# Token rows of an expert by indirect transfer and eight turns in place of sixteen picking products, and down weights in runs of 8192 bytes, in a two-layer decoder trunk

## The chip, the core and the metric

The kernel runs on one core of one Trainium2 chip. Five engines work side by side: TensorE (PE; its weight loads are listed as PEld), VectorE (DVE), ScalarE (ACT), GpSimd (POOL) and SyncE (SP), which here issues nearly all transfers. Each engine takes its instructions in order and waits on semaphores for the others; sixteen DMA engines move the data. The metric is the time of one execution on the device, in microseconds (us).

## The reference, cut to what matters

A batch of 256 tokens of 1024 values passes through two layers: an even one (a convolution mixer beside a gated MLP, then a dense SwiGLU) and an odd one (attention in a window, then a top-2-of-8 mixture of experts), and a final norm. The change lies in the mixture of experts:

```python
logits = jnp.dot(xf, router_w, preferred_element_type=jnp.float32)
top_vals, top_idx = lax.top_k(logits, TOP_K)            # 2 of 8 experts for each token
gates = jax.nn.softmax(top_vals, axis=-1)
...
x_rows = xf[row_token].reshape(n_blocks, MOE_BLOCK, D)   # rows of tokens, sorted by expert
def expert_block(args):
    xb, e = args
    return (jax.nn.silu(xb @ wg[e]) * (xb @ wu[e])) @ wd[e]
...
y = jnp.zeros((N, D), xn.dtype).at[row_token].add(y_rows * row_gate[:, None].astype(xn.dtype))
```

Everything is in 32 bits. `wg` and `wu` of an expert are 1024 x 3584, `wd` is 3584 x 1024, so that the eight experts have 352 MB of weights, all of which are read once.

## The kernel before, in words

**Precision.** TensorE works on fp32r values. Each operand is split into a high part (ScalarE rounds it, L667 for the expert weights) and a low part (VectorE subtracts, L1081), and a product is the sum of three (high x high, high x low, low x high).

**Pieces.** Weights come in pieces of 1 MB (128 partitions x 2048 values) into a ring of 14 slots. An expert has EP = 42 pieces, in seven passes j of six: two of gate weights, two of up weights, two of down weights. SP's queue issues a piece when the piece 14 before it has been used (`expert_load`, L456); the semaphore `piece_used` is TensorE's mark for this. ScalarE writes its copies into six slots of its own and waits for the same mark, six pieces back. A gate or up piece is 4 x 128 rows of 512 values (runs of 2048 bytes); a down piece is two groups of 128 rows of 1024 values, of which partition p takes row p of each (runs of 4096 bytes, L467).

**Blocks.** A block is one expert with up to 128 seats for its tokens. The first block is expert 0; the other seven are ordered by how many tokens they have, so that blocks 1, 3, 5 and 7 are *narrow*: at most 64 seats. There the high and the low part of the tokens stand side by side in the 128 columns of TensorE's weights, two products do in place of three, and the two halves are added by a product with a fixed matrix (`fold_halves`, L1836).

**Gather.** For block b VectorE makes `pick`, a matrix of ones and zeros of tokens x seats (`make_pick`, L1299, in pass 4 of the block before). At the end of the block before, TensorE multiplies the token rows `xn` by `pick`, 8 x 2 products (`gather`, L1800), so that the tokens of the block arrive in two banks of PSUM already turned (values x seats); ScalarE and VectorE split them into `gT_hi` and `gT_lo` (L751, L1315, L1318). Seats without a token get zeros.

**A pass.** TensorE (`expert_block`, L1897): gate products; the turn of the hidden activations of the pass before (`transpose_hidden`, L1877, four turns); in pass 4 the turn of `pick` and the product that gives each seat its gate value (`turn_pick`, L1889); up products; in passes 0 to 3 the scatter of the block before; down products of the pass before. At the end of a block follow the turn of pass 6, the gather for the next block, and the last down products. VectorE (L1337) in the same pass: subtractions, the low part of the turned activations (`hidden_lo`, L1321), more subtractions, the product of gate and up halves (`e_a`, L1362), the addition of scattered rows. At the end of a block it first subtracts the first pieces of the next block (three behind a wide block, two behind a narrow one, L1372 to L1374), then makes the last low part and the parts of the gathered tokens.

**Before the experts.** ScalarE scales the token rows in two tiles (`scale_tokens`, L727); POOL makes small constants at the start and masks for the attention and has nothing to do after that.

A second set of eight blocks runs when an expert has more tokens than seats; with these inputs it does not run.

Of the kernel before, what the change touches and what calls it, by code (L numbers as in the profile page):

```python
# [18 lines left out]
F32 = mybir.dt.float32  # L19
# [6 lines left out]
P = 128  # L26
# [83 lines left out]
def build(nc, x, positions, final_norm_g, ev_norm1_g, ev_w_in, ev_conv_w, ev_ln_g, ev_ln_b,  # L110
# [61 lines left out]
    iota_s = sb("iota_s", [P, P])  # L172
    cmax_f = sb("cmax_f", [P, 1])
# [104 lines left out]
    gate_col = sb("gate_col", [P, TT])  # L278
    pickT = sb("pickT", [P, T], F32R)
    gate_slot = sb("gate_slot", [P, 1])  # L280
# [45 lines left out]
    gT_whole_ready = sem("gT_whole_ready")  # L326
    halves_in, halves_done, fold_ready = sem("halves_in"), sem("halves_done"), sem("fold_ready")


    x_v = x[0].rearrange("(a p) d -> p a d", p=P)  # L330
    out_v = out[0].rearrange("(a p) d -> p a d", p=P)
# [85 lines left out]

    norm_gains = (ev_norm1_g[0], ev_norm2_g[0], od_norm1_g[0], od_norm2_g[0], final_norm_g)
# [9 lines left out]
    def _(sp):  # L428
# [72 lines left out]
        with sp.If(most > P):  # L501
            with sp.Fori(0, NE) as b:
# [9 lines left out]
    def _(pool):  # L512
# [9 lines left out]

        nc.gpsimd.iota(expert_at[:], pattern=[[1, NE]], base=0, channel_multiplier=0,
# [13 lines left out]
        for k in range(RH):  # L537
# [10 lines left out]
                                base=0, pattern=[[0, 2], [-1, P]], channel_multiplier=1).then_inc(pool_const, 1)  # L548


    @block.scalar
    def _(act):
# [212 lines left out]
        def expert_block(b, narrow, follows):  # L765
# [31 lines left out]
            for half in range(2):  # L797
                if half == 0 and follows is None:
                    act.wait_ge(y_half, 1 if b[2] == NE - 1 else 2)
                else:  # L800
                    act.wait_ge(piece_used, count(b, EP, FRONT + EP))
                nc.scalar.activation(ey_hi[:, N * half:N * half + N], bank[4 + half][:], ACT.Copy,
                                     scale=gate_slot[:, 0:1]).then_inc(ey_hi_ready, 1)
# [48 lines left out]
    def _(dve):  # L852
# [380 lines left out]
        dve.wait_ge(pool_narrow, 1 + 2 * NE)  # L1233
# [16 lines left out]
        def weigh_experts():  # L1250
# [9 lines left out]
            nc.vector.tensor_copy(gate_col[:], gate_e[:, :, 0])  # L1260
# [38 lines left out]
        def make_pick(b, narrow):  # L1299
# [3 lines left out]
            nc.vector.tensor_copy(gate_col[:], gate_of[:, :, bass.ds(blk, 1)].rearrange("p a o -> p (a o)"))  # L1303
# [33 lines left out]
        def expert_block(b, n, narrow, follows, first=False):  # L1337
# [3 lines left out]
            for j in range(EU):  # L1341
# [39 lines left out]
            for half in range(2):  # L1381
                dve.wait_ge(ey_hi_ready, count(n, 2, 3 + half))
                c = slice(N * half, N * half + N)
                nc.vector.scalar_tensor_tensor(out=ey_lo[:, c], in0=bank[4 + half][:], scalar=gate_slot[:, 0:1],
# [57 lines left out]
    def _(pe):  # L1442
# [365 lines left out]

        def both_halves(dst, w, t, start, stop):
# [79 lines left out]
        def turn_pick(b):  # L1889

            for a in range(TT):
                nc.tensor.transpose(bank[7][:, P * a:P * a + P], pick[:, a, :], ident[:])
            for a in range(TT):
                ins = mm(bank[7][:, T:T + 1], pick[:, a, :], gate_col[:, a:a + 1], start=a == 0, stop=a == TT - 1)
            ins.then_inc(pick_t, 1)

        def expert_block(b, n, narrow, follows):  # L1897

            nb = narrow_place(b)
            for j in range(EU):  # L1900
# [17 lines left out]
                if j < 2:  # L1918
                    pe.wait_ge(ey_hi_ready, count(n, 2, j + 1))
                    pe.wait_ge(ey_lo_ready, count(n, 2, j + 1))  # L1920
                if j < 4:
# [35 lines left out]
        with pe.If(most > P):  # L1957
            pe.wait_ge(pick_ready, NE * TT + TT)
            gather()
# [26 lines left out]
```

## Time and profile before

| what | value |
|---|---|
| time, median of three runs | 1301.81 us (1301.46 to 1303.23) |
| profiled execution | 1299.76 us, its span 1298.0 us |
| granted TensorE clock | 0.997 of full speed (2.4 GHz) |
| TensorE busy | 1271.6 us, 98% |
| VectorE busy | 1088.6 us, 84% |
| ScalarE busy | 882.0 us, 68% |
| POOL busy | 7.0 us, 1% |
| transfers | 419.20 MB, 323 GB/s on average, 393 to 396 in most of the second half |
| chain that ended last | PE 74%, DVE 22%; of it the gather (L1804) 2% |

The span is the time between the first and the last instruction of the profiled execution. The chain is followed back from the last instruction: at each step to what released it. Matmuls are pipelined, so that the busy time of TensorE is not the time at its peak: an instruction of 0.40 us starts every 0.23 us. A matmul of fp32 has two records, a turn has one.

### The profile page before, as it was taken

What the parts mean: (1) busy time and instruction counts of PE and PEld (TensorE: products, weight loads), DVE (VectorE), ACT (ScalarE), POOL (GpSimd) and SP (SyncE); (2) the same over time, 40 slices, a digit from 0 to 9 for tenths busy, and PEclk for the clock granted to TensorE, in tenths of its full rate; (3) what the DMA queues carried; (4) which work ended last, traced back from release to release, by engine and by line L of the source; (5) the groups of instructions that cost most, each with busy time, mean ns of one, the idle gap of its engine ahead of it and who ended that gap; (6) DMA issues with size and microseconds to landing.
All of it is one profiled execution on the core that took longest, in us unless ns stands there. A gap on an engine that the chain in (4) does not pass through costs nothing.

```text
span 1298.0 us, 16615 instructions
## 1 busy us (share of the span) xinstructions
PE 1271.6 (98%) x6534; PEld 1040.1 (80%) x6538; DVE 1088.6 (84%) x971; ACT 882.0 (68%) x777; POOL 7.0 (1%) x43
## 2 busy tenths in 40 slices
PE   8999999999999999999999999999999999999995
PEld 6989999988887888677888776888877688887774
DVE  6786555567869997999988799998889999888996
ACT  5354443354447777888777789876778887677884
POOL 0001000000000000000000000000000000000000
PEclk9999999999999999999999999999999999999998
DMA  9757555554059999999999999999999999999991
GB/s 326 259 163 246 181 182 191 195 182 159 1 197 394 394 395 354 388 394 394 394 394 395 386 395 393 394 394 394 394 383 395 395 393 393 393 393 382 394 396 73
DMA packets 194277, 419.20 MB, mean 323 GB/s; under 512 B 8592, under 2 KB 40848, under 8 KB 194192
## 3 DMA queue, kind: packets, MB, share of 16 engines
q1 hardware_dynamic: 193184, 415.83, 86.6%
q10 hardware_dynamic: 1008, 2.24, 0.5%
q8 instruction: 54, 0.88, 0.3%
q14 instruction: 31, 0.25, 0.1%
HBM read 416.99 MB, written 1.05 MB: 322 GB/s over the span
## 4 chain that ended last, share of the span: by engine, by line
PE 74%; DVE 22%; issue 1%; ACT 1%; DMA 1%; SPq 0%; DVEq 0%; ACTq 0%
PE bank L1450 58%; DVE low L1081 18%; PE bank L1812 7%; PE bank L1804 2%; PE bank L1880 1%; PE bank L1825 1%; DVE e_a L1362 1%; PE bank L1495 1%; DVE h L1335 1%; DMA ring<-in_ev_w_in 1%; PE bank L1678 1%; DVE eT_hi L1325 1%; PE bank L1839 1%; PE bank L1699 0%; PE bank L1886 0%
## 5 line engine op out<-in xcount | busy, mean ns | idle before, releaser
L1081 DVE TENSOR_TENSOR low<-ring,w_hi 128x2048 fp32r<-128x2048 f32 x336 | 729.7, 2210 | 57.0 <-ACT w_hi L667 56.4
L667 ACT CAST w_hi<-ring 128x2048 fp32r<-128x2048 f32 x336 | 613.8, 1849 | 116.3 <-PE bank L1450 98.8
L1450 PE MATMUL bank<-w_hi,gT_hi 128*128 128x512 f32 x448 | 179.3, 400 | 1.0 <-DVE gT_lo L1318 1.0
L1450 PE MATMUL bank<-w_hi,gT_lo 128*128 128x512 f32 x448 | 176.7, 394 | 0.0
L1450 PE MATMUL bank<-low,gT_hi 128*128 128x512 f32 x448 | 176.6, 394 | 0.0
L1812 PE MATMUL bank<-w_hi,gT_hi 128*128 128x512 f32 x400 | 159.7, 399 | 0.0
L1812 PE MATMUL bank<-low,gT_hi 128*128 128x512 f32 x400 | 157.6, 394 | 0.0
L867 DVE TENSOR_TENSOR low<-ring,w_hi 128x2048 fp32r<-128x2048 f32 x55 | 124.7, 2286 | 16.4 <-ACT w_hi L565 16.2
L1450 PE MATMUL bank<-xT_hi,w_hi 128*128 128x256 f32 x448 | 125.6, 280 | 0.0
L1450 PE MATMUL bank<-xT_hi,low 128*128 128x256 f32 x448 | 125.4, 280 | 0.0
L1450 PE MATMUL bank<-xT_lo,w_hi 128*128 128x256 f32 x448 | 125.3, 280 | 0.0
L565 ACT CAST w_hi<-ring 128x2048 fp32r<-128x2048 f32 x55 | 102.2, 1905 | 6.4 <-DMA ring<-in_ev_w_in 3.6
L1450 PEld LDWEIGHTS bank<-low,gT_hi 128*128 128x128 f32 x448 | 84.1, 188 | 20.5
L1450 PEld LDWEIGHTS bank<-w_hi,gT_hi 128*128 128x128 f32 x448 | 84.1, 188 | 20.2 <-DVE gT_lo L1318 1.2
L1450 PEld LDWEIGHTS bank<-w_hi,gT_lo 128*128 128x128 f32 x448 | 84.2, 188 | 19.0
L1812 PE MATMUL bank<-w_hi,eT_hi 128*128 128x512 f32 x224 | 89.3, 399 | 3.3 <-DVE eT_hi L1325 3.3
L1450 PE MATMUL bank<-w_hi,eT_hi 128*128 128x512 f32 x224 | 89.1, 398 | 0.2 <-DVE eT_lo L1328 0.2
L1812 PEld LDWEIGHTS bank<-w_hi,gT_hi 128*128 128x128 f32 x400 | 75.2, 188 | 16.8
L1812 PEld LDWEIGHTS bank<-low,gT_hi 128*128 128x128 f32 x400 | 75.1, 188 | 16.8
L1450 PE MATMUL bank<-w_hi,eT_lo 128*128 128x512 f32 x224 | 88.4, 395 | 0.0
L1812 PE MATMUL bank<-low,eT_hi 128*128 128x512 f32 x224 | 88.1, 393 | 0.0
L1450 PE MATMUL bank<-low,eT_hi 128*128 128x512 f32 x224 | 88.1, 393 | 0.0
(278 smaller groups left out, 1742.0 us busy)
## 6 DMA issues: line engine op xcount, KB each, us to landing
ring<-in_od_exp_wg SPq DMA_DIRECT2D x112, 1024.0 KB, 13.7
ring<-in_od_exp_wu SPq DMA_DIRECT2D x112, 1024.0 KB, 13.9
ring<-in_od_exp_wd SPq DMA_DIRECT2D x112, 1024.0 KB, 13.7
ring<-in_ev_ffn_wg SPq DMA_DIRECT2D x11, 1024.0 KB, 5.1
ring<-in_ev_ffn_wu SPq DMA_DIRECT2D x11, 1024.0 KB, 5.2
ring<-in_ev_ffn_wd SPq DMA_DIRECT2D x11, 1024.0 KB, 4.9
ring<-in_ev_w_in SPq DMA_DIRECT2D x9, 1024.0 KB, 11.8
ring<-in_od_w_qkv SPq DMA_DIRECT2D x5, 1024.0 KB, 5.1
```

Source lines behind the costliest of these rows:

```text
L565: nc.scalar.copy(w_hi[:, p % SPLITS, :], ring_a[p % RING_A][:]).then_inc(hi_ready, 1)
L667: nc.scalar.copy(w_hi[:, (FRONT + q) % SPLITS, c], ring[q % RING][:, c]).then_inc(hi_ready, 1)
L867: nc.vector.tensor_tensor(low_a[p % RING_A][:], ring_a[p % RING_A][:], w_hi[:, p % SPLITS, :].bitcast(F32), ALU.subtract).then_inc(lo_read ...
L1081: nc.vector.tensor_tensor(low[q % RING][:, c], ring[q % RING][:, c], w_hi[:, (FRONT + q) % SPLITS, c].bitcast(F32), ALU.subtract).then_inc ...
L1325: nc.vector.tensor_tensor(eT_hi[:, :, HALF:P], src[:, :, 0:HALF], eT_hi[:, :, 0:HALF].bitcast(F32), ALU.subtract).then_inc(eT_lo_ready, 1)
L1335: nc.vector.tensor_tensor(hs, hs, dst_bank[:], ALU.add).then_inc(e_added, 1)
L1362: nc.vector.tensor_tensor(e_a[:], e_a[:], bank[2 * (j % 2) + 1][:], ALU.mult).then_inc(e_act, 1)
L1450: ins = mm(dst, fixed, moving, start=start and i == 0, stop=stop and i == 2)
L1495: ins = mm(dst[:, T * c:T * c + T], w[:, k, P * c:P * c + P], t[:, k, :], start=half + c + k + i == 0, stop=k == KT - 1 and i == 2, skip_g ...
L1678: ins = mm(s[:, w * j:w * j + w], qT[:, hq // 2, P * a:P * a + P], kT[:, hq // QPK, hq % 2, 0:w], start=False, stop=j == n - 1)
L1804: ins = mm(bank[2 + k // 4][:, P * (k % 4):P * (k % 4) + P], xn[:, a, P * k:P * k + P], pick[:, a, :], start=a == 0, stop=a == TT - 1)
L1812: ins = mm(dst, t, w[i], start=start and i == 0, stop=stop and i == 1)
```

## The change

What is done otherwise:

- The scaled token rows are stored to a table in HBM (`token_rows`, one row of zeros and 256 rows), in two transfers that POOL issues as each tile is ready.
- For blocks 1 to 7 POOL issues an indirect transfer: row numbers in `row_of` (one per seat, 0 for an empty seat) name the rows of the table that land in `xn[:, 1, :]`, 64 or 128 rows of 4 KB. TensorE then turns the rows, eight turns, into the same banks as before (`turn_rows`).
- The row numbers come from the two products that gave the gate value of each seat: they now have two columns (gate and token number + 1, `gate_col`), and for blocks 1 to 7 they move from pass 4 of the block itself to pass 5 of the block before (`locate`). VectorE copies both columns out there. The gate of a block therefore has two places, by turns.
- A down piece gives partition p the rows 2p and 2p + 1 of its 256 rows: one run of 8192 bytes. The order of the hidden units changes with it, so the turn of the activations reads every second column.

```diff
-                    src, nk = src.rearrange("o (k p) n -> p (o k) n", p=P), 2
+                    src, nk = src.rearrange("o (p k) n -> p (o k) n", p=P), 2
...
+        pool.dma_start(token_rows[0:1, :].rearrange("o (p n) -> (o p) n", n=HALF),
+                       ident[HALF:HALF + D // HALF, 0:HALF]).then_inc(zero_stored, 16)
+        for a in range(TT):
+            pool.wait_ge(xs_ready, a + 1)
+            pool.dma_start(token_rows[1 + P * a:1 + P * a + P, :], xn[:, a, :]).then_inc(tokens_stored[a], 16)
...
+        for b in range(1, NE):
+            w = HALF if b in NARROW else P
+            pool.wait_ge(row_ready, b)
+            pool.wait_ge(gathered, 2 * b)
+            nc.gpsimd.indirect_dma_start(xn[0:w, 1, :], None, token_rows[:, :],
+                                         bass.IndirectOffsetOnAxis(row_of[0:w, 0:1], 0)).then_inc(rows_landed[b], 16)
...
-                    nc.vector.tensor_copy(gate_slot[:], bank[7][:, T:T + 1])
+                    if not by_rows(b):
+                        nc.vector.tensor_copy(gate_of_slots(b), bank[7][:, T:T + 1])
...
+                if j == 5 and by_rows(later(b)):
+                    dve.wait_ge(located, later(b)[2])
+                    nc.vector.tensor_copy(gate_of_slots(later(b)), bank[7][:, 0:1])
+                    nc.vector.tensor_copy(row_of[:], bank[7][:, 1:2]).then_inc(row_ready, 1)
...
+        def locate(b):
+
+            for a in range(TT):
+                ins = mm(bank[7][:, 0:2], pick[:, a, :], gate_col[:, a, :], start=a == 0, stop=a == TT - 1)
+            ins.then_inc(located, 1)
+
+        def turn_rows(b, narrow):
+
+            w = HALF if narrow else P
+            pe.wait_ge(rows_landed[b[2]], 16)
+            for k in range(KT):
+                ins = nc.tensor.transpose(bank[2 + k // 4][:, P * (k % 4):P * (k % 4) + w], xn[0:w, 1, P * k:P * k + P],
+                                          ident[0:w, 0:w])
+                if k % 4 == 3:
+                    ins.then_inc(gathered, 1)
...
-                ins = nc.tensor.transpose(bank[6][:, P * k:P * k + P], e_a[:, P * k:P * k + P], ident[:])
+                units = e_a[:, 2 * P * (k // 2):2 * P * (k // 2 + 1)].rearrange("s (u i) -> s i u", i=2)[:, k % 2, :]
+                ins = nc.tensor.transpose(bank[6][:, P * k:P * k + P], units, ident[:])
...
+                if j == 5 and by_rows(later(b)):
+                    pe.wait_ge(pickT_ready, count(b, 1, 1))
+                    pe.wait_ge(pick_ready, count(b, TT, 2 * TT))
+                    locate(later(b))
...
-                pe.wait_ge(pick_ready, count(b, TT, 2 * TT))
-                gather()
+                if by_rows(later(b)):
+                    turn_rows(later(b), follows == "narrow")
+                else:
+                    pe.wait_ge(pick_ready, count(b, TT, 2 * TT))
+                    gather()
```

How the instructions stand is shown at three places; the semaphores that an instruction waits for are in brackets.

TensorE at the end of the first block, before: the turn of the activations, the gather, the first of the last down products.

```order
L1450 MATMUL bank<-low,eT_hi 128x512
L1880 MATMUL bank<-ident,e_a 128x128 [waits e_act]
L1880 MATMUL bank<-ident,e_a 128x128 x3
L1804 MATMUL bank<-pick,xn 128x128 [waits pick_ready]
L1804 MATMUL bank<-pick,xn 128x128 x15
L1450 MATMUL bank<-w_hi,eT_hi 128x512 [waits lo_ready,eT_lo_ready]
```

The same place now:

```order
L1491 MATMUL bank<-low,eT_hi 128x512
L1938 MATMUL bank<-ident,e_a 128x128 [waits e_act]
L1938 MATMUL bank<-ident,e_a 128x128 x3
L1861 MATMUL bank<-ident,xn 128x64 [waits rows_landed1]
L1861 MATMUL bank<-ident,xn 128x64 x7
L1491 MATMUL bank<-w_hi,eT_hi 128x512 [waits lo_ready,eT_lo_ready]
```

Sixteen products that waited for VectorE's `pick` have become eight turns that wait for a transfer; the down products behind them wait for the low part of the activations as before.

VectorE in passes 4 and 5 of the first narrow block, before:

```order
L1362 TENSOR_TENSOR e_a<-e_a,bank 128x512 [waits halves_done,e_silu]
L1367 COPY gate_slot<-bank 128x1 [waits pick_t]
L1368 CAST pickT<-bank 128x256
L1303 COPY gate_col<-gate_of 128x2
L1306 TENSOR_SCALAR pick<-iota_s,slot_of 128x128 x2
L1081 TENSOR_TENSOR low<-ring,w_hi 128x1024 [waits hi_ready]
L1081 TENSOR_TENSOR low<-ring,w_hi 128x2048 [waits hi_ready] x3
L1325 TENSOR_TENSOR eT_hi<-bank,eT_hi 128x4x64 [waits eT_hi_ready]
L1081 TENSOR_TENSOR low<-ring,w_hi 128x2048 [waits hi_ready] x2
L1362 TENSOR_TENSOR e_a<-e_a,bank 128x512 [waits halves_done,e_silu]
L1081 TENSOR_TENSOR low<-ring,w_hi 128x2048 [waits hi_ready] x4
```

And now:

```order
L1398 TENSOR_TENSOR e_a<-e_a,bank 128x512 [waits halves_done,e_silu]
L1405 CAST pickT<-bank 128x256 [waits pick_t]
L1339 COPY gate_col<-gate_of 128x2
L1342 TENSOR_SCALAR pick<-iota_s,slot_of 128x128 x2
L1116 TENSOR_TENSOR low<-ring,w_hi 128x1024 [waits hi_ready]
L1116 TENSOR_TENSOR low<-ring,w_hi 128x2048 [waits hi_ready] x3
L1361 TENSOR_TENSOR eT_hi<-bank,eT_hi 128x4x64 [waits eT_hi_ready]
L1116 TENSOR_TENSOR low<-ring,w_hi 128x2048 [waits hi_ready] x2
L1398 TENSOR_TENSOR e_a<-e_a,bank 128x512 [waits halves_done,e_silu]
L1410 COPY gate_slot<-bank 128x1 [waits located]
L1411 CAST row_of<-bank 128x1
L1116 TENSOR_TENSOR low<-ring,w_hi 128x2048 [waits hi_ready] x4
```

The copy of the gate has moved from pass 4 to behind the product of pass 5, and the copy of the row numbers stands behind it, ahead of four subtractions.

POOL, whose list ended with the masks, now goes on with these transfers:

```order
L570 DMA token_rows<-ident 16x64 [waits pool_const]
L574 DMA token_rows<-xn 128x1024 [waits xs_ready] x2
L582 DMA xn<-token_rows,row_of 64x1024 [waits row_ready,tokens_stored1,gathered,tokens_stored0,zero_stored]
L582 DMA xn<-token_rows,row_of 128x1024 [waits gathered,row_ready]
L582 DMA xn<-token_rows,row_of 64x1024 [waits gathered,row_ready]
```

The last two kinds go on by turns until there are seven; each waits for VectorE's copy of the row numbers and for the turns of the block before.

## Rows read from the trace of the kernel before

**Rows 1.** The page's first line.

```profile
span 1298.0 us, 16615 instructions
```

**Rows 2.** Stretches from gather to gather: length, busy times, granted clock, transfer share, GB/s.

```profile
504.07:604.27 100.20, 99.49 (x435) 73.34 (x434) 95.06 (x68) 87.19 (x76) 0.00 (x0) 1.00 1.01 380
604.27:728.94 124.67, 124.67 (x572) 101.58 (x571) 112.08 (x72) 89.72 (x61) 0.00 (x0) 1.00 1.04 394
728.94:829.13 100.19, 99.48 (x434) 73.36 (x433) 95.05 (x68) 87.13 (x76) 0.00 (x0) 1.00 1.04 392
```

**Rows 3.** The chain in order of time: start, length, what.

```profile
503.80 0.44 PE bank L1880 x4
504.23 3.57 PE bank L1804 x32
...
576.67 0.07 DVE gate_slot L1367
...
590.60 8.81 DVE low L1081 x4
```

**Rows 4.** Instructions in order of time at the end of the first (wide) block.

```profile
498.93 6.69 DVE L1081 TENSOR_TENSOR low<-ring,w_hi 128x2048 fp32r<-128x2048 f32 x3
...
505.53 0.68 DVE L1328 TENSOR_TENSOR eT_lo<-bank,eT_hi 128x512 fp32r<-128x512 f32 x1
...
507.56 0.48 PE L1450 MATMUL bank<-w_hi,eT_hi 128*128 128x512 f32 x1
```

**Rows 5.** The same at the end of the second (narrow) block.

```profile
602.86 4.49 DVE L1081 TENSOR_TENSOR low<-ring,w_hi 128x2048 fp32r<-128x2048 f32 x2
...
607.26 0.42 DVE L1325 TENSOR_TENSOR eT_hi<-bank,eT_hi 128x256 fp32r<-128x256 f32 x1
...
607.76 0.48 PE L1812 MATMUL bank<-w_hi,eT_hi 128*128 128x512 f32 x1
```

**Rows 6.** Weight loads: of the turns (least, middle, most ns), of a product (mean ns).

```profile
L1880 PEld LDWEIGHTS bank<-ident,e_a x224: 137/140/148, 403.3 to 1278.2; 128*128 128x128 f32 x112
...
L1450 PEld LDWEIGHTS bank<-low,gT_hi 128*128 128x128 f32 x448 | 84.1, 188 | 20.5
```

**Rows 7.** Transfers in two stretches of 4 us: down pieces alone, gate and up pieces alone.

```profile
DMA packets 424, 1.64 MB, mean 410 GB/s; under 512 B 24, under 2 KB 24, under 8 KB 424
...
DMA packets 779, 1.55 MB, mean 388 GB/s; under 512 B 22, under 2 KB 22, under 8 KB 779
```

**Rows 8.** One load in the third block: its issue, us to landing, ScalarE's reads around it.

```profile
598.95 2.53 SPq L470 DMA_DIRECT2D ring<-in_od_exp_wu  x1
...
ring<-in_od_exp_wu SPq DMA_DIRECT2D x1, 1024.0 KB, 14.7
...
613.29 3.73 ACT L667 CAST w_hi<-ring 128x2048 fp32r<-128x2048 f32 x2
```

**Rows 9.** ScalarE ahead of the first block, and the stretch's busy times and transfers.

```profile
369.13 1.14 ACT L730 ACTIVATE xn<-xn,rstd 128x1024 f32<-128x1024 f32 x1
...
375.99 1.90 ACT L667 CAST w_hi<-ring 128x2048 fp32r<-128x2048 f32 x1 [2.58 <-DMA ring<-in_od_exp_wu]
377.80 0.63 ACT L718 ACTIVATE e_a<-h 128x512 f32<-128x512 f32 x1
...
366.00:372.00 6.00, 6.00 (x38) 5.23 (x36) 2.31 (x8) 3.76 (x6) 0.00 (x0) 1.00 0.00 0
```

**Rows 10.** Waits: who for whom, us in total, times, longest.

```profile
ACT w_hi L667 <- DMA ring<-in_od_exp_wu: 2.6, 1, 2.6
```

**Rows 11.** VectorE's product of pass 5 in the third (wide) block; POOL's longest instruction.

```profile
707.63 0.68 DVE L1362 TENSOR_TENSOR e_a<-e_a,bank 128x512 f32<-128x512 f32 x1
...
14.46 1.16 POOL L529 TENSOR_SCALAR_AFFINE_SELECT sp_w<-sp_w 128x512 f32<-128x512 f32 x1 [11.74 <-DMA sp_w<-in_ev_spatial_w]
```

More of the change, by code:

```diff
@@ L172, in build @@
     iota_s = sb("iota_s", [P, P])
+    row_at = sb("row_at", [P, TT])
     cmax_f = sb("cmax_f", [P, 1])
@@ L277, in build @@
     pick = sb("pick", [P, TT, P])
-    gate_col = sb("gate_col", [P, TT])
+    gate_col = sb("gate_col", [P, TT, 2])
+    row_of = sb("row_of", [P, 1], U32)
     pickT = sb("pickT", [P, T], F32R)
-    gate_slot = sb("gate_slot", [P, 1])
+    gate_slot = sb("gate_slot", [P, 2])
     bank = [ctx.enter_context(nc.psum_tensor(f"bank{i}", [P, N], F32)) for i in range(8)]
@@ L326, in build @@
     gT_whole_ready = sem("gT_whole_ready")
+    zero_stored, tokens_stored = sem("zero_stored"), [sem(f"tokens_stored{a}") for a in range(TT)]
+    located, row_ready, restored = sem("located"), sem("row_ready"), sem("restored")
+    rows_landed = [sem(f"rows_landed{b}") for b in range(NE)]
     halves_in, halves_done, fold_ready = sem("halves_in"), sem("halves_done"), sem("fold_ready")
     x_v = x[0].rearrange("(a p) d -> p a d", p=P)
+    token_rows = nc.dram_tensor("token_rows", (1 + T, D), F32).ap()
     out_v = out[0].rearrange("(a p) d -> p a d", p=P)
@@ L416, in place, with gate_of_slots, by_rows @@
         return first if var is None else var * step + first
+    def gate_of_slots(b):
+        i = b[2] % 2 if b[0] is None else 0
+        return gate_slot[:, i:i + 1]
+    def by_rows(b):
+        return b[0] is None and 0 < b[2] < NE
     norm_gains = (ev_norm1_g[0], ev_norm2_g[0], od_norm1_g[0], od_norm2_g[0], final_norm_g)
@@ L501, in _ @@
         with sp.If(most > P):
+            sp.wait_ge(gathered, 2 * NE)
+            sp.dma_start(xn[:, 1, :], token_rows[1 + P:1 + T, :]).then_inc(restored, 16)
             with sp.Fori(0, NE) as b:
@@ L521, in _ @@
                        allow_small_or_imprecise_dtypes=True).then_inc(pool_const, 1)
+        nc.gpsimd.iota(row_at[:], pattern=[[P, TT]], base=1, channel_multiplier=1,
+                       allow_small_or_imprecise_dtypes=True).then_inc(pool_narrow, 1)
         nc.gpsimd.iota(expert_at[:], pattern=[[1, NE]], base=0, channel_multiplier=0,
@@ L1232, in _ @@
         dve.wait_ge(ld_gain[1], 16 * 2)
-        dve.wait_ge(pool_narrow, 1 + 2 * NE)
+        dve.wait_ge(pool_narrow, 2 + 2 * NE)
         for half in range(2):
@@ L1259, in weigh_experts @@
                                                     in1=gate_e[:, a, :], op0=ALU.mult, op1=ALU.add))
-            nc.vector.tensor_copy(gate_col[:], gate_e[:, :, 0])
+            nc.vector.tensor_copy(gate_col[:, :, 0], gate_e[:, :, 0])
+            nc.vector.tensor_copy(gate_col[:, :, 1], row_at[:])
         def rank_experts():
@@ L1302, in make_pick @@
             blk = place(b)
-            nc.vector.tensor_copy(gate_col[:], gate_of[:, :, bass.ds(blk, 1)].rearrange("p a o -> p (a o)"))
+            nc.vector.tensor_copy(gate_col[:, :, 0], gate_of[:, :, bass.ds(blk, 1)].rearrange("p a o -> p (a o)"))
             for a in range(TT):
@@ L1383, in expert_block @@
                 c = slice(N * half, N * half + N)
-                nc.vector.scalar_tensor_tensor(out=ey_lo[:, c], in0=bank[4 + half][:], scalar=gate_slot[:, 0:1],
+                nc.vector.scalar_tensor_tensor(out=ey_lo[:, c], in0=bank[4 + half][:], scalar=gate_of_slots(b),
                                                in1=ey_hi[:, c].bitcast(F32), op0=ALU.mult,
@@ L1807, in gather @@
                     ins.then_inc(gathered, 1)
+        def locate(b):
+            for a in range(TT):
+                ins = mm(bank[7][:, 0:2], pick[:, a, :], gate_col[:, a, :], start=a == 0, stop=a == TT - 1)
[8 more added lines that the diff above has]
+                    ins.then_inc(gathered, 1)
         def both_halves(dst, w, t, start, stop):
@@ L1891, in turn_pick @@
             for a in range(TT):
-                nc.tensor.transpose(bank[7][:, P * a:P * a + P], pick[:, a, :], ident[:])
-            for a in range(TT):
-                ins = mm(bank[7][:, T:T + 1], pick[:, a, :], gate_col[:, a:a + 1], start=a == 0, stop=a == TT - 1)
+                ins = nc.tensor.transpose(bank[7][:, P * a:P * a + P], pick[:, a, :], ident[:])
+            if not by_rows(b):
+                for a in range(TT):
+                    ins = mm(bank[7][:, T:T + 1], pick[:, a, :], gate_col[:, a, 0:1], start=a == 0, stop=a == TT - 1)
             ins.then_inc(pick_t, 1)
@@ L1920, in expert_block @@
                     pe.wait_ge(ey_lo_ready, count(n, 2, j + 1))
+                if j == 0 and by_rows(b):
+                    pe.wait_ge(row_ready, b[2])
                 if j < 4:
@@ L1958, in _ @@
             pe.wait_ge(pick_ready, NE * TT + TT)
+            pe.wait_ge(restored, 16)
             gather()
```

5 lines of the change are left out of this document (4 added, 1 removed).

## The prediction

> **What bounds the kernel now.** I read the page's span first [rows 1], then the busy table by stretches, then the chain of waits across two borders between experts, then single instructions at these borders. Most of the run is eight expert blocks of 42 weight pieces each, by turns wide (128 seats) and narrow (64 seats). The stretches show the rhythm [rows 2]: from one gather to the next a narrow block takes 100.2 us, a wide one 124.67, and the next narrow one 100.19, so a pair takes 224.87. TensorE is busy all through a wide block; a narrow one is VectorE's, whose chain is the subtraction L1081, four at a time for 8.81 us [rows 3]. The transfers are close behind both: 394 GB/s in the wide block and 392 in the narrow one, at a share of 1.04. A pair is therefore three races at once: TensorE in one half, VectorE in the other, and the weights over both. Yet ScalarE, which reads each piece first, waited for a piece once, for 2.6 us [rows 10].
>
> How near the weights are is read at one piece: the load issued at 598.95 lands 14.7 us later, at 613.65; ScalarE reads it in the second copy of the pair that starts at 613.29, so at 613.29 + 3.73 - 1.91 = 615.1 [rows 8]. The margin is 1.4 us, at the end of a narrow block's debt, the narrowest place I found.
>
> **The change part by part.** First the gather. Its 32 matmul records stand 3.57 us in the chain; four turns of the same size stand 0.44 [rows 3], so eight turns are 0.88. TensorE is through 2.7 us earlier at each of seven borders, 18.8 us if nothing else were late. Something is. The next instructions are the last down products, which wait for the low half of the turned activations, and VectorE makes it only after subtractions of the next block that stand ahead of it in its order. Behind a wide block: three subtractions from 498.93, then the low half from 505.53 to 506.21; the products start at 507.56 [rows 4]. With the turns TensorE is ready at 504.23 + 0.88 = 505.1 and then waits until 506.2: 1.35 us gained, not 2.7. Behind a narrow block: two subtractions from 602.86, the low half from 607.26 to 607.68; the products start at 607.76 [rows 5]. There 0.08 us is gained and TensorE stands some 2.5 us instead. The borders repeat to a hundredth (pairs of 224.87, rows 2), so the sum is 4 x 1.35 + 3 x 0.08 = 5.6 us. Behind a wide border everything is paced by TensorE's use marks, so the shift carries into VectorE's chain.
>
> The two products that find the gate move from pass 4 to pass 5 with a second column: nothing. VectorE waits for them behind the value product of pass 5, which TensorE issues later still, so the added wait is free. The added copy of the row numbers stands in VectorE's chain: the like copy of the gate is 0.07 us there [rows 3], on the path in three narrow blocks: 0.2 us lost.
>
> The rows. POOL issues their transfer when VectorE has copied the row numbers, behind pass 5. In a narrow block this is at 590.6 [rows 3]; the turns must be done by 607.68, so they must start by 606.8: a cover of 16.2 us. In a wide block VectorE is there at 708.3 [rows 11], and the border comes at 728.94 [rows 2]: over 20 us. The trace has no transfer by row numbers; the nearest row is a weight piece of twice the size, 14.7 us with all that is queued ahead of it [rows 8]. Cost between nothing and the rival below; I take nothing, since the cover is longer than the row.
>
> The store of the token rows. ScalarE ends the first tile at 370.3; the transfers stand idle (0 GB/s from 366 to 372) until the fourth weight piece, for which ScalarE waits until 375.99; behind it in its queue is the square at 377.80 that leads to the routing of the second tile [rows 9]. The first store (512 KB, 1.28 us at 410 GB/s, rows 7) falls partly into the idle time and partly beside that piece. Between 0 and 1.28 us, 2.6 if stores go at half rate, and no gain is possible; I take 0.9, as POOL's start is likely to use up most of the idle time. The second store follows when the second tile is scaled, and has its part in the 0.5 us below.
>
> The runs of 8192 bytes. A stretch with down pieces alone has 424 packets for 1.64 MB and 410 GB/s, one with gate and up pieces alone 779 for 1.55 MB and 388 [rows 7]: a 1.049 MB piece is 2.557 us at 4096 bytes and 2.703 at 2048. 256 packets fewer save 0.146 us, so 128 fewer should save 0.073, and 28 down pieces in a pair 2.0 us. Bounds: nothing, or as much again as the halving before (0.146, 4.1 us a pair); I take 2.0. It is worth only what it does for the margin: a pair needs 56 x 2.703 + 28 x 2.557 = 222.9 us of transfer now; less 2.0, and 192 rows of 4 KB more (0.79 MB, 1.9 us), it needs 222.8. Compute will need 224.87 - 1.43 + 0.07 = 223.5. The weights still keep ahead, by less; at the narrow place 1.28 us go to the 128 rows and about 0.85 come back. For lateness of single pieces I charge 0.5 us in all.
>
> The Trainium skill has a rule that speaks against the runs: in "DMA: Bandwidth & Descriptors", section SWDGE vs HWDGE vs iDMA, a packet is preferably of 4096 bytes or less. By it a down piece would get no faster, and the second rival's time would come out; the step from 2048 to 4096 in the rows doesn't reach far enough to test it.
>
> The stride of two. 224 turns of the activations read every second value as weights; that load is 140 ns now, beside 188 for a product's load [rows 6]. No row of the trace shows a stride in a TensorE operand. Below nothing there is no reason; above, a doubling to 280 ns. I take nothing, the row that is nearest being the same turn. The Trainium skill says the same from another side ("SBUF — State Buffer", Door 1: lines of 16 bytes are read at full rate when two accesses fall into each), which no row here shows.
>
> **Sum.** -5.6 + 0.2 + 0.9 + 0.5 = -4.0 us. The profiled execution had a span of 1298.0 and took 1299.76, 2.05 below the median of the runs; against it 1295.8, against the median of 1301.81 it is 1297.8.
>
> **The rivals.** *Rows late (slower).* The rows could wait behind the weights already queued and POOL could wait for VectorE. Price: 14.7 us as a queued weight piece, 1.28 for 512 KB, 2.23 for one subtraction (6.69 for three, rows 4), 1.16 for POOL's own work (its longest row, rows 11): 19.4 us against a cover of 16.2. TensorE then stands 3.2 us at each of three narrow borders, 9.7 in all; the wide borders still cover it. -4.0 + 9.7 gives 1307.5. It decides the sign from a landing of 16.2 + 4.0 / 3 = 17.5 us. For it: the queue is at a share of 1.04 and VectorE is never idle in a narrow block. Against: the rows come on a queue of their own. The Trainium skill speaks on both sides: "SBUF — State Buffer", Who interferes with whom, has a GpSimd read wait for a VectorE instruction with two SBUF inputs, which L1081 is, and "DMA: Bandwidth & Descriptors", Queues, rings and completion order, has each engine take packets of the queues in turn, which would let the rows pass. No run here shows either yet.
>
> *The weights become the bound.* If a run of 8192 bytes costs what two of 4096 do, a pair needs 222.9 + 1.9 = 224.8 us of transfer against 223.5 of compute: 1.3 lost per pair, 3.5 pairs, less the margin of 1.4: 3.2 us. -4.0 + 3.2 gives 1301.0. For it: the share of 1.04. Against: the step from 2048 to 4096 paid.
>
> *POOL holds VectorE.* If building the addresses keeps VectorE from its subtraction for 1.16 us in three narrow blocks, 3.5 us are lost: 1301.3. Against: nothing in the trace shows VectorE longer beside POOL, but POOL was idle in this stage.
>
> *The stride costs.* If the load doubles, 112 turns in the wide blocks, on TensorE's path, pay 0.14 us each: 15.7 us, 1313.5.
>
> **How the numbers follow.** Forecast 0.56, its own range 1296.2 (no store cost, no late pieces, nothing for the copies) to 1299.5 (2.6 us for the store); weights the bound 0.13; POOL holds VectorE 0.08; rows late 0.15; the stride 0.06; 0.02 for something slower that I don't see. A measurement of this kernel can tell about 0.2%, 2.6 us: faster is under 1299.2, slower over 1304.4. Of the forecast 0.49 lies under 1299.2. So faster 0.49; same 0.07 + 0.13 + 0.08 = 0.28; slower 0.23. The range runs from 1295.0, a little under the likeliest one's best, to 1306.0, most of the way to the rows that come late; the stride's 0.06 and half of late rows lie beyond.
>
> **What would show it.** Turns of 0.9 us in place of 3.57 at seven borders; TensorE then idle about 1.1 us behind wide blocks and 2.5 behind narrow ones, released by VectorE's low half (right) or by the transfer of the rows (rows late). Pairs of about 223.4 us. Stretches of down pieces above 415 GB/s with half the packets. ScalarE still without waits for weights; if it waits in the third, fifth or seventh block, the weights are the bound. The turn of the activations at 0.44 us for four. Subtractions at 2.2 us also beside POOL. The forecast is wrong if TensorE waits for rows at any border, or if the pair doesn't get shorter.

## The result: 1292.0 us, over twice the forecast gain, for a reason that the forecast did not contain

The changed kernel takes 1292.01 us (median; 1290.65 to 1295.82) beside 1301.46 (1299.70 to 1303.23) of the kernel before on the same chip: a ratio of 0.9938, interval 0.9925 to 0.9952, or 9.4 us. The forecast was 1297.8 with a range from 1295.0.

The page of the changed kernel: first line, busy times, granted clock in 40 slices (before: the table of the profile, and [rows 1]).

```profile
span 1288.9 us, 16324 instructions
...
PE 1246.8 (97%) x6370; PEld 1023.1 (79%) x6370; DVE 1088.5 (84%) x979; ACT 882.2 (68%) x777; POOL 40.5 (3%) x54
...
PEclk9999999999999999999999999999999989999998
```

TensorE is busy for 24.8 us less. By the forecast's count (7 borders x 2.7) the gather accounts for 18.9 of them, most of which was to turn into idle time.

**Where the time went.** The first product of the experts starts at 379.64 in the changed kernel, at 386.12 before: 6.5 of the 9.1 us by which the span is shorter are there before any block begins. In the dense layer no instruction is changed, but its products follow each other faster. TensorE's instructions in order of time, columns start, length, what (idle time before it and what ended it in brackets); two products of the dense layer and the first of the experts, before:

```profile
199.97 0.28 PE L1450 MATMUL bank<-xT_hi,low 128*128 128x256 f32 x1
...
200.79 0.28 PE L1450 MATMUL bank<-xT_hi,w_hi 128*128 128x256 f32 x1
...
386.12 0.50 PE L1450 MATMUL bank<-w_hi,gT_hi 128*128 128x512 f32 x1 [0.96 <-DVE gT_lo L1318]
```

and after:

```profile
205.73 0.28 PE L1491 MATMUL bank<-xT_lo,w_hi 128*128 128x256 f32 x1
...
206.52 0.28 PE L1491 MATMUL bank<-xT_hi,low 128*128 128x256 f32 x1
...
379.64 0.50 PE L1491 MATMUL bank<-w_hi,gT_hi 128*128 128x512 f32 x1 [0.92 <-DVE gT_lo L1354]
```

From the first of the two dense products to the second are seven steps: 0.82 us against 0.79, so 117 against 113 ns for one product. Over some 310 products of each of the three kinds the mean from start to start is 117.3 against 113.6.

**The blocks.** Stretches from the first down product behind a border to the next one (columns and lengths as in [rows 2]), and a piece of the first:

```profile
499.71:601.37 101.66, 98.69 (x408) 72.53 (x408) 96.14 (x70) 87.86 (x76) 9.40 (x1) 0.98 1.02 389
601.37:723.67 122.30, 120.90 (x546) 99.29 (x546) 110.74 (x72) 88.77 (x61) 2.70 (x1) 1.00 1.04 396
723.67:823.65 99.98, 97.00 (x408) 71.35 (x409) 96.10 (x70) 88.11 (x76) 9.36 (x1) 1.00 1.04 397
...
945.94:1049.55 103.61, 98.80 (x409) 72.38 (x409) 96.69 (x70) 88.35 (x76) 2.75 (x1) 0.98 1.04 398
...
500.31:503.72 3.41, 3.41 (x10) 2.63 (x9) 1.23 (x2) 1.36 (x3) 0.00 (x0) 0.50 1.02 379
```

The wide block is 2.4 us shorter, more than the 1.35 of its border. The narrow blocks, which were to stay at 100.2, take 101.66, 99.98 and 103.61. In the first of them the granted clock is 0.50, the level of 1.2 GHz, for 3.41 us; before the change it never fell there. In the third it falls again, and ScalarE waits for weights.

**The first borders went as the forecast has them.** The chain in pass 5 of the second block and at the end of the third:

```profile
584.24 8.81 DVE low L1116 x4
...
716.41 6.61 DVE low L1116 x3
723.02 0.61 DVE eT_lo L1364
723.63 0.04 issue
723.67 5.84 PE bank L1491 x24
```

VectorE's low half ends TensorE's idle time behind a wide block, as predicted. At the end of the second block, a narrow one:

```profile
597.83 0.28 PE L1938 MATMUL bank<-ident,e_a 128*128 128x128 f32 x1
600.05 1.09 PE L1861 MATMUL bank<-ident,xn 128*128 128x128 f32 x8 [1.94 <-DMA xn<-token_rows,row_of]
601.37 0.50 PE L1869 MATMUL bank<-w_hi,eT_hi 128*128 128x512 f32 x1 [0.22 <-DVE eT_hi L1361]
...
600.90 0.42 DVE L1361 TENSOR_TENSOR eT_hi<-bank,eT_hi 128x256 fp32r<-128x256 f32 x1
```

Here the rows came late, but the wait lies inside the one for the low half: the products start at 601.37 because VectorE ends eT_hi's low part at 601.32, and that does not depend on the rows.

### The profile page after: what moved, and what is told of

Its sections match the earlier page's. It is cut to its first block, busy times and chain, and to the rows that moved or that the text cites. A ratio compares the mean times of both kernels' runs of the same rounds, so it can differ in the third digit from the quotient of the medians.

```text
span 1288.9 us, 16324 instructions
## 1 busy us (share of the span) xinstructions
PE 1246.8 (97%) x6370; PEld 1023.1 (79%) x6370; DVE 1088.5 (84%) x979; ACT 882.2 (68%) x777; POOL 40.5 (3%) x54
## 4 chain that ended last, share of the span: by engine, by line
PE 67%; DVE 26%; DMA 3%; issue 2%; ACT 2%; SPq 0%; DVEq 0%; ACTq 0%
PE bank L1491 54%; DVE low L1116 20%; PE bank L1869 6%; DMA ring<-in_od_exp_wu 2%; PE bank L1938 1%; DVE e_a L1398 1%; DVE low L902 1%; DVE h L1371 1%; PE bank L1536 1%; PE bank L1882 1%; DMA ring<-in_ev_w_in 1%; PE bank L1719 1%; DVE eT_hi L1361 1%; ACT w_hi L702 1%; PE bank L1740 1%
## 5 line engine op out<-in xcount | busy, mean ns | idle before, releaser
L902 DVE TENSOR_TENSOR low<-ring,w_hi 128x2048 fp32r<-128x2048 f32 x55 | 124.8, 2286 | 15.7 <-ACT w_hi L600 15.5
L1869 PE MATMUL bank<-low,eT_hi 128*128 128x512 f32 x224 | 90.1, 402 | 0.0
L1491 PE MATMUL bank<-low,eT_hi 128*128 128x512 f32 x224 | 89.2, 398 | 0.0
L1869 PEld LDWEIGHTS bank<-w_hi,gT_hi 128*128 128x128 f32 x400 | 75.5, 189 | 15.8
## 6 DMA issues: line engine op xcount, KB each, us to landing
ring<-in_od_exp_wd SPq DMA_DIRECT2D x112, 1024.0 KB, 13.8
```

The source lines that it names most:

```text
L902: nc.vector.tensor_tensor(low_a[p % RING_A][:], ring_a[p % RING_A][:], w_hi[:, p % SPLITS, :].bitcast(F32), ALU.subtract).then_inc(lo_read ...
L1491: ins = mm(dst, fixed, moving, start=start and i == 0, stop=stop and i == 2)
```

## The experiments

### Where the tiles lie

The diff adds a tile, `row_at`, 8 bytes per partition, in the middle of the list of tiles. In the built programs it takes 32 bytes, and the tiles that stand behind it move by 32: the turned tokens `xT_hi` from byte 150560 to 150592, and likewise half of the ring, the tokens and activations of the experts. 150560 leaves 32 when divided by 128, 150592 leaves 64.

**pad_only**: the kernel before, and

```diff
     iota_s = sb("iota_s", [P, P])
+    pad = sb("pad", [P, 8])
```

> The kernel before with one unused tile of 32 bytes per partition behind iota_s, so that every tile allocated later (tokens and activations turned, seven of the fourteen ring slots) lies 32 bytes further, as the change's row_at makes it; no instruction is changed. Theory 1 (places): TensorE is slower when its operands start 32 bytes past a multiple of 64 than when they start at one. Then the 128x256 products of the dense layer go from 117.3 to about 113.5 ns from start to start, the experts begin about 6.5 us earlier, each later wide block is about 1.1 us shorter: about 1292, up to 1295 if weights come late. Theory 2 (the execution): the shorter products are a matter of the single execution or of where the instructions lie; then 117.3 ns and 1301.5 us.

Measured: 1290.17 us, ratio 0.9910 (0.9896 to 0.9923). Products of the dense layer at 113.6 ns, the experts begin at 379.63, to a hundredth as in the changed kernel. Theory 1. Its first pair of blocks:

```profile
500.44:600.49 100.05, 99.05 (x435) 73.41 (x434) 95.92 (x68) 88.24 (x76) 0.00 (x0) 1.00 1.01 380
600.49:724.18 123.69, 123.69 (x573) 101.58 (x572) 111.06 (x71) 88.59 (x60) 0.00 (x0) 1.00 1.04 394
```

With not one instruction changed the wide block is 1.0 us shorter than in [rows 2]. An unused tile gives more than the whole change.

**change_old_places**: the changed kernel with `pad` behind `row_at`.

> The whole change with one more unused tile of 32 bytes behind row_at, so that the tiles lie 64 bytes further than before and have their old remainder of 32. Theory 1 (places): the products are back at 117.3 ns, and what is left is the change's own: the predicted -4.0 less what the stride costs, so 1297 to 1299. Theory 2 (the change's own instructions make all of it): 1292, with products at 113.5 ns.

Measured: 1305.45 us, 1.0029 (1.0018 to 1.0039): slower than before. Products at 118.4 ns. Both theories missed the size; the tiles now leave 96 of 128, so a run with the very old addresses was needed.

**change_same_places**: `row_at` and `row_of` are allocated last, and no other tile moves.

> The whole change with row_at and row_of allocated last, so that every tile that was there before lies at exactly its old address. Theory 1 (the change by itself gains nothing): at the old remainder of 128 too, not only of 64, the first product of the dense layer is back at 117.3 ns and the wide border's gain of 1.3 us is taken back by a granted clock of 0.5 for 3.4 us behind each wide border (wide blocks about 123.4, narrow ones about 101.7): 1300 to 1304. Theory 2 (the 4 us that the run with 64 bytes more was slower came from a worse remainder): 1297 to 1298, the forecast.

Measured: 1305.54 us, 1.0028 (1.0018 to 1.0039), products at 117.3 ns. Theory 1, and worse than its range. The change itself costs 0.28%, 3.6 us. Together with the tile's 0.9910 this is 0.9910 x 1.0028 = 0.9938: the ratio of the changed kernel. That it fits to the last digit is luck, as either factor is known to about 0.001 and the changed kernel pays in another way: its clock falls less often, and its ScalarE waits for weights 25 times, 19.3 us in all, against once here.

```profile
511.18:613.01 101.83, 99.08 (x408) 72.48 (x409) 96.18 (x70) 87.85 (x76) 9.40 (x1) 0.98 1.01 383
613.01:736.61 123.60, 122.23 (x546) 99.29 (x547) 110.87 (x72) 88.81 (x62) 2.70 (x1) 1.00 1.04 396
736.61:838.42 101.81, 99.06 (x408) 72.49 (x408) 96.18 (x70) 87.83 (x76) 9.37 (x1) 0.98 1.03 395
```

The wide block gains 1.07 us, and the narrow blocks beside it lose 1.6 each, with a granted clock of 0.98: a pair takes 225.43, 0.56 more than before.

**pad_96**: as pad_only, with 96 bytes (`[P, 24]`).

> The kernel before with an unused tile of 96 bytes in the place of the 32: the turned tokens start at a multiple of 128 in place of an odd multiple of 64. Theory 1 (the multiple of 64 decides): as with 32 bytes, products at 113.5 ns and 1290 us. Theory 2 (the multiple of 128 decides more): below 113 ns and under 1288. Theory 3 (any shift does it): the same as theory 1, but then a run shifted by 64 bytes could not have been at 118 ns, as it was.

Measured: 1297.76 us, 0.9973 (0.9962 to 0.9983). All three theories missed: two kinds of product want two different places.

```profile
506.91:606.68 99.77, 98.23 (x435) 73.34 (x434) 95.81 (x68) 88.23 (x76) 0.00 (x0) 1.00 1.03 386
606.68:728.78 122.10, 122.10 (x574) 101.61 (x572) 110.92 (x71) 88.71 (x60) 0.00 (x0) 1.00 1.04 394
```

The wide block is down to 122.10, but the experts begin at 387.45, and ScalarE now waits 40 times for weights, 27.4 us in all, which makes the later narrow blocks longer (102.53 us in the sixth block). Mean from start to start, in ns, over the three kinds of product in the dense layer (from 120 to 295 us) and those with the experts' tokens (625 to 715; the remainder is that of the address of the tokens' tiles, `xT_hi` and `gT_hi`):

| remainder of 128 | kernels | dense, 128x256 | experts, 128x512 |
|---|---|---|---|
| 32 | before, change_same_places | 117.3 | 234.6, 234.8 |
| 64 | pad_only, after | 113.6 | 232.9, 231.9 |
| 96 | change_old_places | 118.4 | 234.2 |
| 0 | pad_96 | 119.9 | 229.8 |

`w_hi` lies at the same address in all of them. So in the dense products of `xT_hi` with `w_hi` it is the moving operand whose place counts, in the experts' products of `w_hi` with `gT_hi` the one that is loaded as weights.

### The two parts apart

**rows_old_places**: change_old_places without the runs and the stride.

> The indirect transfer of rows and the eight turns alone, down weights in runs of 4096 bytes, tiles with the old remainder of 32. Theory 1: four wide borders gain 1.3 us each, the row copies and the store cost about 1: 1296 to 1298, and the turns of the activations at the old spacing. Theory 2: the rows' 3.7 MB make the weights late without the longer runs: 1300 to 1302, with waits of ScalarE for weights in the later narrow blocks.

Measured: 1307.13 us, 1.0043 (1.0029 to 1.0058). Nearer to theory 2, and slower than it. ScalarE waits for weights 18 times, 17.2 us in all (once, 2.6 us, before): once for 3.96 us ahead of the first block, once in a wide block, 16 times in the narrow ones, of which the fourth block takes 103.12 us. change_old_places, the same with the runs, waits once.

**runs_old_places**: the kernel before with the two places of the diff for `od_exp_wd` and the turn.

> The kernel before with the down weights in runs of 8192 bytes and the turn with a stride of two, nothing else. Theory 1: compute sets the pace here, transfers are covered, so the runs give nothing and the stride takes up to 112 turns x 11 ns = 1.2 us: 1301.5 to 1302.7, with the turn's starts 11 ns further apart than before. Theory 2: the runs shorten each pair by up to 2 us: 1294 to 1299.

Measured: 1302.40 us, 1.0009 (1.0000 to 1.0018). Theory 1. The weight loads of the activation turns (columns: least, middle, most ns; of before in [rows 6]):

```profile
L1881 PEld LDWEIGHTS bank<-ident,e_a x224: 194/204/216, 407.0 to 1284.0; 128*128 128x128 f32 x112
```

The stride makes the load 64 ns longer. Part of it lies beside other work: four turns stand 0.47 us in the chain, 0.44 before. The first pair is 225.34 us long, 0.47 more than before.

### The clock behind the turns

**same_clock_kept**: change_same_places, and behind the turns of `turn_rows`

```diff
+            if narrow:
+                for _ in range(7):
+                    mm(bank[7][:, 0:P], ident[:], ident[:], start=True, stop=True)
```

> As the run with every tile at its old address, and TensorE does seven products of the identity with itself behind the eight turns at the four wide borders, some 1.56 us, into a bank that nobody reads then: it fills the idle time there and changes no result. Theory 1 (turns and idle time let the clock fall, and its price is the border's gain): the granted clock stays at 1.0 behind the wide borders, narrow blocks go from 101.7 to about 100.1, four times 1.6 = 6 us less than without the products: 1294 to 1297. Theory 2 (the narrow block is longer because of POOL or the late rows): the clock stays up, but the narrow blocks remain at 101.7 and the time too.

Measured: 1302.73 us, 1.0014 (1.0005 to 1.0023). Half of theory 1 held: narrow blocks are back at 100.26, but the wide ones became longer.

```profile
509.84:610.10 100.26, 97.70 (x412) 71.67 (x410) 96.04 (x70) 87.78 (x75) 9.40 (x1) 1.00 1.02 388
610.10:735.05 124.95, 124.95 (x562) 101.77 (x561) 111.11 (x72) 89.12 (x62) 2.71 (x1) 0.99 1.04 396
```

TensorE in order of time shows why:

```profile
608.82 1.60 PE L1861 MATMUL bank<-ident,xn 128*128 128x128 f32 x8 [1.99 <-DMA xn<-token_rows,row_of]
610.10 0.80 PE L1872 MATMUL bank<-w_hi,eT_hi 128*128 128x512 f32 x1
...
611.12 0.63 PE L1872 MATMUL bank<-w_hi,eT_hi 128*128 128x512 f32 x1
...
612.76 0.40 PE L1872 MATMUL bank<-w_hi,eT_hi 128*128 128x512 f32 x1
```

A product of 0.40 us takes 0.63: the clock now falls behind the narrow border, where TensorE stands idle for the rows, and a wide block is TensorE's.

**same_clock_both**: the same with ten more products ahead of the wait for the rows where the next block is wide.

> The whole change with all old tiles at their old addresses, TensorE's idle time filled at both kinds of border: seven products of the identity behind the turns at wide borders, ten ahead of the turns at narrow ones (2.2 us, while it waits for the rows), results unused. Theory 1 (idle time beside turns brings the clock down once in each pair, wherever it is left): no granted clock of 0.5 from the second block to the seventh, pairs of about 223.9 us (before 224.88, with the products at wide borders alone 225.2), 1298 to 1300. Theory 2 (the clock comes down once in a pair whatever TensorE does there): a fall in each pair at another place, pairs of 225, 1302 to 1304.

Measured: 1300.40 us, 0.9995 (0.9986 to 1.0004). Theory 1: in the profiled execution no clock of 0.5 from the first block to the seventh (over all executions the mean granted clock is 0.993 to 0.997, in change_same_places 0.989 to 0.992), and

```profile
507.93:608.19 100.26, 99.53 (x431) 73.53 (x429) 96.03 (x70) 87.84 (x76) 9.40 (x1) 1.00 1.03 392
608.19:731.99 123.80, 123.80 (x560) 100.87 (x561) 111.02 (x72) 88.87 (x62) 2.70 (x1) 1.00 1.04 395
```

The falls cost the change 1.0028 - 0.9995, 0.33% or 4.3 us, and without them it is worth nothing that can be measured. The pairs say the same: 225.43 less 224.06 is 1.37 us, 4.1 over three pairs. The sixteen products of the gather were no mere cost: they kept TensorE at work where it now turns and waits. The Trainium skill says that turns do not keep the clock up in the way that products do ("TensorE: Matmul & The Clock Gate", Part 4: PE-mode transpose). These runs fit that but do not show it by itself, as the added products change both the turns' share and the idle time. Turned rows are not needed for a fall: in two_places below, which keeps the gather, the clock falls in the sixth block behind an idle time of 1.42 us.

**low_sooner**: the changed kernel with

```diff
-            early = EARLY - 1 if narrow else EARLY
+            early = EARLY - 1
```

> The changed kernel with VectorE's last low part behind two subtractions of the next block, not three, also at the wide borders. Theory 1 (the low half ends TensorE's idle time there): the low half waits for ScalarE's high half at 498.3 in place of 498.97, TensorE starts 0.7 us sooner at four borders and is idle for 0.9 us: 1292.0 less 2.8 = 1289, less if the clock then stays up. Theory 2 (weights are the bound by now): the blocks start sooner and ScalarE waits longer for weights in the later narrow blocks: 1291 to 1293.

Measured: 1290.19 us, 0.9909 (0.9897 to 0.9922), 0.3% under the changed kernel, between the two theories. From the turn of pass 6 to the down products it takes 2.04 us in place of 2.67 at wide borders, as theory 1 has it, but the clock still falls and weights are late in the later narrow blocks.

### POOL's transfer

In narrow blocks POOL's indirect transfer takes 9.4 us (once 2.75, where VectorE had to wait for a late weight), in wide ones 2.1 to 2.7: the POOL column of the stretches. **pool_alone**: change_same_places; in narrow blocks VectorE waits behind its copy of the row numbers until POOL is through.

```diff
+            nc.gpsimd.memset(built[:, b:b + 1], 0.0).then_inc(rows_built, 1)
...
+                    if narrow:
+                        dve.wait_ge(rows_built, later(b)[2])
```

> The whole change with all old tiles at their old addresses, and in the narrow blocks VectorE waits behind the copy of the row numbers until POOL has built the addresses of its transfer. Theory 1 (VectorE's subtractions, one behind the other with two inputs in SBUF, hold POOL up): POOL's 9.4 us in narrow blocks become 2.1 to 2.7, the rows land some 9 us after the copy and TensorE no longer waits for them; VectorE loses about 3 us in each of three narrow blocks, 1305 + 9 = 1314, less up to 3 x 1.7 if the clock then stays up. Theory 2 (POOL's work takes 9.4 us in a narrow block for another reason, such as the number of rows): it stays at 9.4, VectorE loses 10 us in each, 1330 or more.

Measured: 1311.51 us, 1.0079 (1.0062 to 1.0096), from two executions; theory 1. POOL and VectorE in the second block:

```profile
594.99 0.99 POOL L584 DMA_INDIRECT xn<-token_rows,row_of  x1 [103.32 <-DVE row_of L1414]
```

```profile
594.57 0.14 DVE L1414 CAST row_of<-bank 128x1 uint32<-128x1 f32 x1
596.13 4.49 DVE L1119 TENSOR_TENSOR low<-ring,w_hi 128x2048 fp32r<-128x2048 f32 x2 [1.42 <-POOL built L586]
```

0.99 us alone, 9.40 beside four subtractions that follow each other without a gap for 8.91 us. It fits the Trainium skill's rule ("SBUF — State Buffer", Who interferes with whom) that a GpSimd read waits for VectorE's instructions with two inputs in SBUF; which access of POOL's waits is not shown. Nothing is gained by the wait: VectorE loses 1.4 us in each of the three narrow blocks, and the clock falls five times in the blocks, against four in change_same_places.

### What the finding is good for

**two_places**: the kernel before with `pad` as in pad_only, and

```diff
+    pad_b = sb("pad_b", [P, 16])
     ey_lo = sb("ey_lo", [P, D], F32R)
```

> The kernel before with two unused tiles: 32 bytes as in the run of 1290 us, and 64 more ahead of the tiles that only the later stages have, so that the turned tokens of the dense layer start at an odd multiple of 64 and the experts' tiles at a multiple of 128. Theory 1 (each product has the speed of its own operands' addresses): 113.5 ns in the dense layer as with 32 bytes, 227 ns in the experts as with 96 bytes; the experts begin at 379.6 and wide blocks take about 122; compute would then end some 8 us before the run with 32 bytes, but narrow blocks become longer by waits for weights (pairs of 222.9 us by the transfers' need): 1283 to 1288. Theory 2 (addresses of all tiles together decide): no better than the 1290 with 32 bytes.

Measured: 1289.50 us, 0.9910 (0.9897 to 0.9923). Each product has the speed of its own operands' place (113.6 and 229.5 ns), and the time is that of pad_only: theory 1 in the mechanism, not in the gain. ScalarE now waits 42 times for weights, and the sixth block grows to 103.31 us, with a clock that falls:

```profile
942.83:1046.14 103.31, 100.28 (x435) 74.48 (x434) 96.37 (x68) 88.53 (x76) 0.00 (x0) 0.98 1.04 394
...
ACT w_hi L669 <- DMA ring<-in_od_exp_wu: 11.8, 16, 2.7
ACT w_hi L669 <- DMA ring<-in_od_exp_wd: 11.5, 18, 0.9
ACT w_hi L669 <- DMA ring<-in_od_exp_wg: 6.4, 8, 1.0
```

**two_places_runs**: the same with the runs of 8192 bytes and the stride.

> As the run with the two unused tiles, and the down weights in runs of 8192 bytes with the turn's stride of two. Theory 1 (with faster products the weights are the bound and longer runs relieve them by up to 2 us a pair): fewer waits of ScalarE for weights, 3 to 6 us below the same kernel without the runs, less 1.8 for the stride. Theory 2 (a run of 8192 bytes is no faster than two of 4096): the same waits, and 1 to 2 us slower for the stride.

Measured: 1283.68 us, 0.9868 (0.9853 to 0.9882), the fastest of all. Theory 1: one wait for weights is left, at the place of [rows 10].

```profile
ACT w_hi L669 <- DMA ring<-in_od_exp_wu: 2.6, 1, 2.6
```

```profile
498.80:598.63 99.83, 98.49 (x436) 73.97 (x434) 95.86 (x68) 88.14 (x76) 0.00 (x0) 1.00 1.01 385
598.63:720.98 122.35, 122.35 (x573) 102.19 (x572) 110.86 (x71) 88.73 (x60) 0.00 (x0) 1.00 1.04 398
```

The runs that gave nothing in the kernel before are worth 5.8 us once TensorE is fast enough to outrun the weights. 17.6 us (from 1301.30 on the same chip) are gained with two unused tiles and two places of the diff; the token rows stay with the gather.

## Why the prediction was wrong, point by point

- **Only changed instructions were priced.** The sum starts from the 1301.81 us of before and leaves every other instruction at its old pace; it has no term for where tiles lie. The diff's line for `row_at` moved TensorE's operands, and that alone is 0.9910, some 11 us. This is the step that put the result outside the range. With every old tile in its place the change is slower (1.0028), so that the forecast had the direction right by luck. That the first pair, 101.66 + 122.30 = 223.96 us, lies near the 223.4 foretold is luck too: pad_only, without the change, has 223.74.
- **The borders.** Right in mechanism and nearly in size: from the start of the turn of pass 6 to the down products, wide borders went from 3.93 to 2.67 us (1.26 gained, 1.35 forecast), the first two narrow ones from 3.93 to 3.89. The third took 4.68, as a late weight held up VectorE's low half there.
- **TensorE's idle time was put at nothing.** It was the wrong step in the change's own sum. The idle time at the borders (1.40 us behind the turns, 1.94 ahead of them; 1.1 and 2.5 in the forecast) was predicted and called free, since something else was late, and the sum has no term for the granted clock. Its price came some tenths of a microsecond later, as a clock of 0.5: 4.3 us, most of the borders' 4 x 1.26.
- **The stride.** Taken at nothing, because the nearest row was the same turn without it. The load went from 140 to 204 ns, inside the bounds of 140 and 280, and a pair is 0.47 us longer. The Trainium skill's sentence that the forecast leaned on ("SBUF — State Buffer", Door 1) does not agree with the 204 ns.
- **The rows.** POOL's own work was taken from its longest row, 1.16 us; it was 9.40. Landing 15.5 us behind POOL's start, 15.8 behind VectorE's copy, the rows came after TensorE wanted them, but inside the cover of 16.2 and not at the rival's 19.4. So the forecast's own sign of being wrong, a wait of TensorE for rows, was met without its price of 3.2 us a border (three of which are 9.6, not 9.7): VectorE's low half was as late. Only at the third narrow border of change_same_places and of change_old_places, where the rows landed 16.6 and 16.7 us behind POOL's start, did they end the wait: these borders are 0.6 and 0.7 us longer than before. POOL did not hold VectorE (four subtractions beside it stand 8.81 us in the chain, as in [rows 3]); it was the other way round.
- **The store.** In same_clock_both, where the dense layer runs as before, ScalarE waits 3.60 us for the fourth piece in place of 2.58 and the experts begin 0.77 us later; 0.9 was forecast.
- **The runs.** Stretches of the changed kernel with mostly down pieces move 417 to 423 GB/s with 262 to 273 packets (410 with 424 in [rows 7]): a piece takes 2.48 to 2.51 us, 0.04 to 0.08 less; 0.07 was forecast. The Trainium skill's preference for packets of at most 4096 bytes ("DMA: Bandwidth & Descriptors", SWDGE vs HWDGE vs iDMA), which stands there among what GpSimd builds, did not show as a cost in these transfers of SP's queue.
- **The weights as bound.** Both rows_old_places and two_places show this rival at work, one by more transfers, the other by faster products. So does the changed kernel, by the forecast's sign of a wait in the fifth block: of ScalarE's 25 waits some fall there, the others in the later narrow blocks. The faster products are enough for it, as pad_only has 18 waits, 13.8 us in all.

Without the falls, the pair of same_clock_both is 224.06 us against 224.87: 1.15 from the wide border less 0.47 for the stride leaves 0.68, the measured difference is 0.81. Over 3.5 pairs that is 2.8 us, less the store's 0.77; the medians show 0.9.

## What to carry over

A change that adds a tile moves others: before a difference of a per cent is put down to the code that was changed, run the old code with an unused tile of that size, and the new code with every old tile in its place. Work that looks redundant beside a wait may keep TensorE's clock up; ask of freed TensorE time what the engine does in it. A transfer made faster pays only where transfers are the bound, so try it again after each gain in compute.

## What had not been expected of the hardware

- The place of an fp32r operand of TensorE, in steps of 32 bytes, changes a 128x256 product from 113.6 to 119.9 ns and a 128x512 one from 229.8 to 234.6 ns from start to start; the best remainder for the second kind, 0, is the worst for the first. Why is open: four remainders were tried, always with all tiles of a stage together.
- A granted clock of 0.5 for 3.41 us followed TensorE's turns and idle time at a border and made the narrow block behind it 1.6 us longer, though that one is VectorE's. It came behind all four wide borders in change_old_places, behind three in change_same_places and behind one in the changed kernel; why is open.
- A weight load with a stride of two takes 204 ns in place of 140, but four such turns take only 0.47 us in the chain in place of 0.44.
- POOL's indirect transfer takes 0.99 us beside a waiting VectorE and 9.40 beside one that subtracts without a gap.
